# A two-layer mixer and feed-forward kernel: the token-major projections contracted half by half over four token tiles

## The chip, the cores and the metric

The kernel runs on the 8 cores of one Trainium2 chip, one batch row of 2048 tokens on each core, with no exchange between them. The metric is the device time in microseconds (us) of the slowest core, as the median of several runs. A profile is one profiled execution, read on its slowest core (core 4).

## What is computed

Each of two layers is a mixer and a feed-forward part, both with a residual:

```
h = rms_norm(x, pre_mix_norm)
z = h @ w_in                                  # 1024 -> 1932 columns
c_val, c_gate, p_in, s_u, s_v, q, kc, vc, ks, vs, kw, vw, g = split(z)
mix = concat(conv_group(c_val, c_gate), pool_group(p_in), sgu_group(s_u, s_v),
             nsa_group(q, kc, vc, ks, vs, kw, vw, g))       # attention: compressed, selected, window
x = x + rms_norm(mix @ w_out, post_mix_norm)
h = rms_norm(x, pre_ffn_norm)
x = x + rms_norm(square(relu(h @ ffn_w1)) @ ffn_w2, post_ffn_norm)
```

The change concerns `h @ w_in` for the columns that are wanted token by token: "A" is q, ks and kw (384 columns), which are rotated by position; "B" is s_v, vs, vw and g (396 columns). The other columns ("features") are computed channel by channel.

## The kernel before

**Units.** The work is cut into 8 units u = 0 to 7: two layers of four groups of 512 tokens. A unit has a mixer (head, compress, convolve, attend, tail) and then a feed-forward part (`feed`: w1 at L1103, w2 at L1120). The mixer of one unit runs interleaved with the feed-forward part of an earlier unit, matmul group by matmul group, since each engine executes one list of instructions in order. In that interleaving the head of units 2 to 7 lies among w2 matmuls of an earlier unit; the head of unit 1 lies among the attention of unit 0; the head of unit 0 stands alone.

**What sets the order.** `mixer_plan` lists the steps of a unit with estimated costs and turns them into begin and end times. Every engine's program is written as generators that yield such times (`mt` for the mixer, `ft` for the feed-forward part), and `merged` always runs the one with the smallest time. So a step's place in the list of each engine, the list of GpSimd (POOL) that issues the weight loads among them, follows from these planned times. The run itself is held together by semaphores alone.

**The head.** `head(u)` transposes the normed tokens of four tiles of 128 (L815), and VectorE and ScalarE copy the transposed tokens to `hT` (L1565, L1161): 8 blocks of 128 channels by 512 tokens. Then for A, and then for B, each token tile i is 8 matmuls (L831), one for each block of channels, into PSUM bank b0 + i. After the eighth, `pe_tok` is raised. VectorE rotates tile i of A (L1439 to L1591) and raises `dve_rope`; tile i of B, which writes the same bank, waits for that. ScalarE copies tile i of B out (L1173 to L1175) and raises `act_tok`; feature i, for i up to 3, writes the same bank and waits for that. The features follow (L851): nine of 8 matmuls each, `feat` 0 to 8.

**The weights.** A unit's mixer weights are 14 pieces. Pieces 0 and 1 are the first and second 512 channels of A, pieces 2 and 3 those of B, pieces 4 to 8 hold the features in pairs, 9 is for compress, and 10 to 13 are the output projection. They pass through four buffers, `wm`, in turn, so piece 4 (feat 0 and 1) goes where piece 0 was, piece 5 where piece 1 was, and so on. `load_wm` issues a piece's load from POOL (L655 to L665) when the last user of its buffer is done, and `PIECES` names that user: for pieces 0 and 1 it is tile 3 of A, for 2 and 3 tile 3 of B. POOL also issues the loads of the feed-forward weights, 512 KB each, into seven buffers `ws` (L781), and small copies for the convolution (L744). All these loads use one queue.

```
PIECES = [("A", 3), ("A", 3), ("B", 3), ("B", 3), ("feat", 1), ("feat", 3), ("feat", 5), ("feat", 7), ("feat", 8),
          ("hid", 0), ("out", 6), ("out", 6), ("out", 7), ("out", 7)]
def wm_time(u, k):                      # POOL's place for a load: when the user of its buffer is planned to end
    uu, kk = user(u, k)
    return mt(uu, *PIECES[kk], 1)
```

Of the kernel before, what the change touches and what calls it, by code (L numbers as in the profile page):

```python
# [73 lines left out]
def host_consts():  # L74
# [43 lines left out]
FEATS = [("gate", 0), ("val", 0), ("gate", 1), ("val", 1), ("kvc", 0), ("pool", 0), ("u", 0), ("pool", 1), ("u", 1)]  # L118
NF = len(FEATS)

PIECES = [("A", 3), ("A", 3), ("B", 3), ("B", 3), ("feat", 1), ("feat", 3), ("feat", 5), ("feat", 7), ("feat", 8),
          ("hid", 0), ("out", 6), ("out", 6), ("out", 7), ("out", 7)]
NPIECE = len(PIECES)
NWM = 4
# [62 lines left out]
def mixer_plan(u):  # L187
    g = u % NG
    ns = len(STEPS[g])
    rows = [(("hT", i), 0.6) for i in range(4)] + [(None, 3.5)]  # L190
    rows += [(("A", i), 1.3) for i in range(4)] + [(("B", i), 1.35) for i in range(4)]
    rows += [(("feat", n), 1.75) for n in range(5)] + [(("qk", k), 0.6) for k in range(3)]
    rows += [(("feat", n), 1.75) for n in range(5, 9)]
    rows += first_middle() if u == 0 else middle()
    turns = {LAST[g][b] + LAG for b in LAST[g] if b != (0, 1)}
    for n in range(ns + LAG):
        rows.append((("s", n), 0.6))
        if u == 0 and n == 3:
            rows += [(("sgu", 0), 0.9), (("sgu", 1), 0.9)]
        if n in turns:  # L200
            rows.append((None, 2.2))
        if 0 < u < NU - 1 and n - 1 in N1_SQ or u and n == CONV_AT[2]:
            rows.append((None, 1.0))
    rows += [(("ct", 0), 0.6), (None, 4.0), (("ot", 0), 0.6), (None, 1.0)]
    for n in range(8):
        rows += [(("out", n), 1.75), (None, 0.9 if n in (3, 5) else 0.0)]
    rows += [(None, 5.0)] + [(("hT2", i), 0.6) for i in range(4)] + [(None, 2.8)]
    return Plan(rows)


def first_middle():
    rows = [(None, 0.5), (("hid", 0), 4.0), (("conv", 0), 3.5), (("cw2", 0), 0.3), (("conv", 1), 3.5), (("sel", 0), 0.1), (("ckT", 0), 0.1), (None, 0.5)]
    rows += [(("cq", h), 0.3) for h in range(4)] + [(("pool", 0), 0.3), (("pool", 1), 0.3)]
    return rows + [(None, 1.0)] + [(("cp", h), 0.4) for h in range(4)] + [(None, 2.5)]
# [14 lines left out]
def joined(p):  # L229

    q = MIX[1].begin
    knots = [(0.0, mt(0, "s", 8)), (q["B", 0], mt(0, "s", 32)), (q["feat", 4], mt(0, "out", 2)), (q["feat", 5], mt(0, "out", 7, 2)),
             (q["hid", 0], 0.88), (1.0, 1.88)]
    for (p0, t0), (p1, t1) in zip(knots, knots[1:]):
        if p <= p1:
            return t0 + (t1 - t0) * (p - p0) / (p1 - p0)


def mt(u, name, k, after=0):

    p = MIX[u].end[name, k] if after else MIX[u].begin[name, k]
    return (joined(p) if u == 1 else u - 0.12 + p) + 1e-4 * after
# [23 lines left out]
def build_program(tables):  # L266
# [14 lines left out]
    with ExitStack() as st:  # L281
        def sb(name, shape, dt=F32):
            return st.enter_context(nc.sbuf_tensor(name, list(shape), dt))
# [7 lines left out]
        ps = st.enter_context(nc.psum_tensor("ps", [128, 8, 512], F32))  # L291
# [4 lines left out]
        hT = sb("hT", [128, 8, 512], BF16)  # L296
# [126 lines left out]
        pe_tok = signal("pe_tok")  # L423
# [20 lines left out]
        act_hT = signal("act_hT")  # L444
# [19 lines left out]
        dve_hT = signal("dve_hT")  # L464
        dve_rope = signal("dve_rope")
# [33 lines left out]
        T, A, V, G_ = nc.tensor, nc.scalar, nc.vector, nc.gpsimd  # L499
# [14 lines left out]
        def piece(u, k):  # L514
            if early(u, k):
                return fTflat[:, 2048 * ((k - 4) % 6):2048 * ((k - 4) % 6 + 1)]
            return wm[:, turn(u, k) % NWM, :]
# [118 lines left out]
        def pool_program():  # L636
            q = Queue(nc.gpsimd)
            dma = nc.gpsimd.dma_start

            def load_wm(u, k):  # L640
                l = u // NG
                if user(u, k) is not None:
                    uu, kk = user(u, k)
                    name, j = PIECES[kk]
                    if name in ("A", "B"):
                        q.wait_ge(*pe_tok.at(uu, name, j))
                    elif name == "feat":
                        q.wait_ge(*pe_feat.at(uu, j))
                    elif name == "hid":
                        q.wait_ge(*pe_cmp.at(uu, "hid"))  # L650
                    else:
                        q.wait_ge(*pe_out.at(uu, j))
                slot = piece(u, k)
                if k < 2:
                    t = dma(out=slot[:, 0:1536], in_=P["w_a"][l, k])  # L655
                elif k < 4:
                    t = dma(out=slot[:, 0:1584], in_=P["w_b"][l, k - 2])
                elif k < 8:
                    t = dma(out=slot, in_=P["w_feat"][l, k - 4])
                elif k < 9:  # L660
                    t = dma(out=slot[:, 0:1024], in_=P["w_feat"][l, 4, :, 0:1024])
                elif k < 10:
                    t = dma(out=slot, in_=P["cmp_w1"][l])
                else:
                    t = dma(out=slot, in_=P["w_out"][l, k - 10])  # L665
                t.then_inc(*piece_in(u, k).inc(u, k))

            def wm_time(u, k):
# [7 lines left out]
                uu, kk = user(u, k)  # L676
                return mt(uu, *PIECES[kk], 1)

# [113 lines left out]
        def pe_program():  # L792
            q = Queue(nc.tensor)

            def wait_wm(u, k):
                q.wait_ge(*piece_in(u, k).at(u, k))

            def head(u):
                l, g = divmod(u, NG)
                b0 = head_bank(u)  # L800
                qr = rotated(u)[1]

                for i in range(4):
# [10 lines left out]
                    for c in range(8):  # L814
                        t = T.transpose(psb[:, b0 + c // 2, (c % 2) * 512 + i * 128:(c % 2) * 512 + (i + 1) * 128],  # L815
                                        hn[:, i, c * 128:(c + 1) * 128], identb[:])
                    t.then_inc(*pe_hn.inc(u, "mix", i))

                for n, (name, wid) in enumerate((("A", 384), ("B", 396))):
                    for i in range(4):  # L820
                        yield mt(u, name, i)
                        if n == 0:
                            q.wait_ge(*dve_hT.at(u, "mix"))
                            q.wait_ge(*act_hT.at(u, "mix"))
                        else:
                            q.wait_ge(*dve_rope.at(u, i))
                        for c in range(8):
                            if c % 4 == 0:
                                wait_wm(u, 2 * n + c // 4)
                            w = piece(u, 2 * n + c // 4)[:, (c % 4) * wid:(c % 4 + 1) * wid]  # L830
                            t = T.matmul(ps[:, b0 + i, 0:wid], lhsT=hT[:, c, i * 128:(i + 1) * 128], rhs=w, start=(c == 0), stop=(c == 7))  # L831
                        t.then_inc(*pe_tok.inc(u, name, i))


                def feature(n):
# [22 lines left out]
                for k in range(3):  # L858
# [6 lines left out]
                    for i in range(4):  # L865
                        for a in range(2):
                            t = T.transpose(psb[0:64, b0 + 1 + k, a * 512 + i * 128:a * 512 + (i + 1) * 128], qr[:, i, 128 * k + 64 * a:128 * k + 64 * a + 64], identb[:])
# [1116 lines left out]
```

## Time and profile before

| | |
|---|---|
| median of 3 runs | 1654.78 us (1651.22 to 1657.05) |
| the profiled execution | 1653.6 us |
| its span on core 4, first to last instruction | 1652.5 us (the other cores: 1645.2 to 1651.3) |
| TensorE matmul (PE) busy | 1539.8 us, 93% |
| VectorE, ScalarE, GpSimd busy | 50%, 47%, 23% |
| queue of the weight loads (q0) | 58416 packets, 191.72 MB, 71.6% of 16 DMA engines' time |
| granted TensorE clock, mean of core 4 | 0.979 |

Busy times are of core 4. A matmul's row gives its modelled duration, which is longer than the distance to the next one, because matmuls are pipelined; the distance of starts tells what a stream of them costs. "Idle before" in brackets is the time in which the engine did nothing ahead of a row, with what ended it. A load's time is from its issue to its landing.

### The profile page before, as it was taken

What the parts mean: (1) busy time and instruction counts of PE and PEld (TensorE: products, weight loads), DVE (VectorE), ACT (ScalarE), POOL (GpSimd) and SP (SyncE); (2) the same over time, 40 slices, a digit from 0 to 9 for tenths busy, and PEclk for the clock granted to TensorE, in tenths of its full rate; (3) what the DMA queues carried; (4) which work ended last, traced back from release to release, by engine and by line L of the source; (5) the groups of instructions that cost most, each with busy time, mean ns of one, the idle gap of its engine ahead of it and who ended that gap; (6) DMA issues with size and microseconds to landing.
All of it is one profiled execution on the core that took longest, in us unless ns stands there. A gap on an engine that the chain in (4) does not pass through costs nothing.

```text
span 1652.5 us, 32986 instructions; the slowest of 8 cores (1645.2 to 1652.5 us)
## 1 busy us (share of the span) xinstructions
PE 1539.8 (93%) x10934; PEld 786.7 (48%) x11120; DVE 820.5 (50%) x1719; ACT 784.4 (47%) x1609; POOL 377.6 (23%) x893
## 2 busy tenths in 40 slices
PE   6588999999999999999999999999999989999997
PEld 3354454545544455454454444554454544544442
DVE  6565742477323773236744486155841467313612
ACT  3355475334753457633354336543476334764321
POOL 3123210142102421014221332014210142001110
PEclk9789999999999999999999999999999999999998
DMA  9889878999869999599999999989987899757993
GB/s 200 160 174 196 150 141 190 163 178 196 174 131 166 177 193 225 110 172 177 217 172 194 163 209 163 210 161 160 212 170 153 168 168 224 134 86 156 197 178 98
DMA packets 89830, 283.70 MB, mean 172 GB/s; under 512 B 13856, under 2 KB 21024, under 8 KB 89408
## 3 DMA queue, kind: packets, MB, share of 16 engines
q0 software_dynamic: 58416, 191.72, 71.6%
q1 hardware_dynamic: 30192, 89.53, 16.3%
q8 instruction: 94, 1.54, 0.4%
q14 instruction: 72, 0.59, 0.2%
q10 hardware_dynamic: 1056, 0.31, 0.1%
HBM read 433.29 MB, written 33.55 MB: 283 GB/s over the span
## 4 chain that ended last, share of the span: by engine, by line
PE 73%; DMA 9%; DVE 6%; issue 5%; ACT 4%; POOL 2%; DVEq 0%; ACTq 0%; POOLq 0%; SPq 0%
PE ps L1120 23%; PE ps L1103 21%; PE ps L1061 6%; PE ps L851 5%; PE ps L995 4%; DMA wm<-w_feat 3%; PE ps L831 3%; PE ps L1015 3%; DMA kwin<-sgu_b 3%; DMA ws<-ffn_w 2%; PE ps L993 2%; PE ps L942 2%; PE ps L897 1%; DVE ps L1813 1%; PE ps L1069 1%
## 5 line engine op out<-in xcount | busy, mean ns | idle before, releaser
L1120 PE MATMUL ps<-ws,fT 128*128 128x512 bf16 x1968 | 502.5, 381 | 8.7 <-DMA ws<-ffn_w 4.7
L1103 PE MATMUL ps<-hT,ws 128*128 128x512 bf16 x1970 | 498.0, 383 | 10.2 <-ACT fT L1360 3.2
L781 POOL DMA_DIRECT2D ws<-ffn_w x256 | 138.6, 542 | 953.6 <-PE ps L1120 548.3
L1281 ACT ACTIVATE PT<-ps 128x512 bf16<-128x512 f32 (+3 forms) x544 | 261.6, 493 | 121.5 <-PE ps L1015 97.9
L1103 PEld LDWEIGHTS ps<-hT,ws 128*128 128x128 bf16 x2048 | 177.5, 98 | 182.8 <-issue 21.3
L1120 PEld LDWEIGHTS ps<-ws,fT 128*128 128x128 bf16 x2048 | 179.9, 98 | 170.7 <-issue 10.2
L1869 DVE TENSOR_TENSOR fT<-yb 128x512 bf16<-128x512 f32 x200 | 137.4, 700 | 132.3 <-ACT yb L1360 131.8
L1360 ACT ACTIVATE yb<-ps 128x512 f32<-128x512 f32 x200 | 119.2, 597 | 172.3 <-PE ps L1103 157.3
L1015 PE MATMUL ps<-vaug,PT 128*128 128x65 bf16 x1648 | 138.2, 194 | 3.8 <-DVE RG L1782 3.7
L1015 PEld LDWEIGHTS ps<-vaug,PT 128*128 128x128 bf16 x1648 | 106.3, 98 | 64.4 <-issue 7.1
L851 PE MATMUL ps<-hT,wm 128*128 128x512 bf16 x493 | 116.7, 379 | 13.1 <-DMA wm<-w_feat 10.7
L995 PE MATMUL ps<-qx,kslc 96*128 96x512 bf16 (+3 forms) x320 | 112.1, 351 | 2.7 <-ACT PT L1281 2.2
L831 PE MATMUL ps<-wm,hT 128*128 128x396 bf16 (+1 forms) x512 | 97.4, 337 | 3.8 <-ACT hT L1161 3.4
L1776 DVE RECIPROCAL hden<-ps 128x8 f32<-128x8 f32 x32 | 6.6, 205 | 179.5 <-PE ps L1015 179.2
L851 PEld LDWEIGHTS ps<-hT,wm 128*128 128x128 bf16 x504 | 48.2, 98 | 74.0 <-issue 18.4
L1360 ACT ACTIVATE fT<-ps 128x512 f32<-128x512 f32 x56 | 33.5, 598 | 97.1 <-PE ps L1103 81.4
L993 PE MATMUL ps<-qx,kwin 96*128 96x512 bf16 (+3 forms) x224 | 68.4, 306 | 6.7 <-ACT PT L1281 4.2
L831 PEld LDWEIGHTS ps<-wm,hT 128*128 128x128 bf16 x512 | 50.2, 99 | 45.7 <-issue 9.6
L1446 DVE RECIPROCAL rsm<-stm 128x1 f32<-128x1 f32 x68 | 11.1, 163 | 121.0 <-ACT stm L1133 120.8
L997 PE MATMUL ps<-tri,identb 128*128 128x128 bf16 x256 | 57.3, 224 | 0.0
L744 POOL DMA_DIRECT2D RG<-gT x112 | 55.1, 502 | 9.1 <-DVE gT L1619 8.6
L1304 ACT ACTIVATE hT<-ps 128x1024 bf16<-128x1024 f32 x28 | 28.5, 1019 | 58.2 <-PE ps L1061 58.2
(268 smaller groups left out, 1913.1 us busy)
## 6 DMA issues: line engine op xcount, KB each, us to landing
ws<-ffn_w POOLq DMA_DIRECT2D x256, 512.0 KB, 11.5
xm<-x SPq DMA_DIRECT2D x32, 512.0 KB, 15.0
x_d<-xm SPq DMA_DIRECT2D x32, 512.0 KB, 7.3
xf<-x_d SPq DMA_DIRECT2D x32, 512.0 KB, 27.0
xm<-x_d SPq DMA_DIRECT2D x32, 512.0 KB, 19.2
wm<-w_feat POOLq DMA_DIRECT2D x28, 512.0 KB, 11.5
wm<-w_out POOLq DMA_DIRECT2D x28, 512.0 KB, 16.4
x_d<-xf SPq DMA_DIRECT2D x16, 512.0 KB, 11.1
```

The source lines that it names most:

```text
L781: dma(out=ws[:, n % NWS, :], in_=src).then_inc(*ws_in[n % NWS].inc(v, k))
L831: t = T.matmul(ps[:, b0 + i, 0:wid], lhsT=hT[:, c, i * 128:(i + 1) * 128], rhs=w, start=(c == 0), stop=(c == 7))
L851: t = T.matmul(ps[:, b0 + n % 4, :], lhsT=w, rhs=hT[:, c, :], start=(c == 0), stop=(c == 7))
L993: t = T.matmul(ps[:, n % 2, 0:ncol], lhsT=kwin[0:96, kt * 128:(kt + 1) * 128], rhs=qx[0:96, h, c0:c0 + ncol], start=True, stop=not (diag o ...
L995: t = T.matmul(ps[:, n % 2, 0:ncol], lhsT=kslc[0:96, kt * 128:(kt + 1) * 128], rhs=qx[0:96, h, c0:c0 + ncol], start=True, stop=not (diag o ...
L1015: t = T.matmul(ps[:, 2 + h % 2, c0:c0 + 65], lhsT=PT[:, N % NPT, (qt - qlo) * 128:(qt - qlo + 1) * 128], rhs=vaug[:, kt, br, :], start=(fi ...
L1061: t = T.matmul(ps[:, bank, :], lhsT=src[:, cc, i * 128:(i + 1) * 128], rhs=w, start=(c == 0), stop=(c == 7))
L1103: t = T.matmul(ps[:, 4 + n % 4, :], lhsT=w, rhs=hT2[:, c, :], start=(c == 0), stop=(c == 7))
L1120: t = T.matmul(ps[:, 4 + ti, :], lhsT=fT[:, s8 * 4 + c, ti * 128:(ti + 1) * 128], rhs=ws[:, slot, c * 512:(c + 1) * 512], start=(s8 == 0 a ...
L1281: A.activation(out=PT[:, N % NPT, 0:ncol], in_=ps[:, n % 2, 0:ncol], func=AF.Exp, scale=SCALE).then_inc(*act_p.inc(N))
L1360: A.activation(out=relu_out(v, n), in_=ps[:, 4 + n % 4, :], func=AF.Relu).then_inc(*act_relu.inc(v, n))
L1869: V.tensor_tensor(fT[:, n, :], r, r, op=ALU.mult).then_inc(*dve_f.inc(v, n))
```

## The change

Each of A and B is cut in two parts of 4 blocks of channels. Part one runs over all four token tiles with the first piece, part two over all four with the second. The plan has steps A1 and B1 for the first parts, each at half of the former cost, and `pe_tok` is raised after each part of each tile. A buffer of piece 0 (or 2) is now free after tile 3 of A1 (or B1), and the load that follows into it has its place there. The number of matmuls, their shapes and the bytes loaded stay the same.

```diff
-PIECES = [("A", 3), ("A", 3), ("B", 3), ("B", 3), ("feat", 1), ...
+PIECES = [("A1", 3), ("A", 3), ("B1", 3), ("B", 3), ("feat", 1), ...
...
-    rows += [(("A", i), 1.3) for i in range(4)] + [(("B", i), 1.35) for i in range(4)]
+    for name, cost in (("A", 0.65), ("B", 0.68)):
+        rows += [((name + "1", i), cost) for i in range(4)] + [((name, i), cost) for i in range(4)]
...
-    knots = [(0.0, mt(0, "s", 8)), (q["B", 0], mt(0, "s", 32)), ...
+    knots = [(0.0, mt(0, "s", 8)), (q["B1", 0], mt(0, "s", 32)), ...
...
-                    if name in ("A", "B"):
+                    if name in ("A1", "A", "B1", "B"):
                         q.wait_ge(*pe_tok.at(uu, name, j))
...
                 for n, (name, wid) in enumerate((("A", 384), ("B", 396))):
-                    for i in range(4):
-                        yield mt(u, name, i)
-                        if n == 0:
-                            q.wait_ge(*dve_hT.at(u, "mix"))
-                            q.wait_ge(*act_hT.at(u, "mix"))
-                        else:
-                            q.wait_ge(*dve_rope.at(u, i))
-                        for c in range(8):
-                            if c % 4 == 0:
-                                wait_wm(u, 2 * n + c // 4)
-                            w = piece(u, 2 * n + c // 4)[:, (c % 4) * wid:(c % 4 + 1) * wid]
-                            t = T.matmul(ps[:, b0 + i, 0:wid], lhsT=hT[:, c, i * 128:(i + 1) * 128], rhs=w, start=(c == 0), stop=(c == 7))
-                        t.then_inc(*pe_tok.inc(u, name, i))
+                    for part in range(2):
+                        for i in range(4):
+                            yield mt(u, name if part else name + "1", i)
+                            if n == 0:
+                                q.wait_ge(*dve_hT.at(u, "mix"))
+                                q.wait_ge(*act_hT.at(u, "mix"))
+                            else:
+                                q.wait_ge(*dve_rope.at(u, i))
+                            wait_wm(u, 2 * n + part)
+                            for c in range(4 * part, 4 * part + 4):
+                                w = piece(u, 2 * n + part)[:, (c % 4) * wid:(c % 4 + 1) * wid]
+                                t = T.matmul(ps[:, b0 + i, 0:wid], lhsT=hT[:, c, i * 128:(i + 1) * 128], rhs=w, start=(c == 0), stop=(c == 7))
+                            t.then_inc(*pe_tok.inc(u, name if part else name + "1", i))
```

Lines behind the plan move down by one in the changed file (L831 becomes L832).

**The loads, POOL, head of unit 2.** Each row is the issue of a load: L781 a feed-forward piece, L657 the pieces of B, L659 the features' pieces 4, 5, 6 and 7; the name in brackets is the semaphore that it waits for. Before:

```order
L781 DMA ws<-ffn_w 128x2048 [waits pe_w2]
L657 DMA wm<-w_b 128x1584 [waits pe_out]
L657 DMA wm<-w_b 128x1584
L781 DMA ws<-ffn_w 128x2048 [waits pe_w2] x4
L659 DMA wm<-w_feat 128x2048 [waits pe_tok]
L659 DMA wm<-w_feat 128x2048
L781 DMA ws<-ffn_w 128x2048 [waits pe_w2]
L659 DMA wm<-w_feat 128x2048 [waits pe_tok]
L659 DMA wm<-w_feat 128x2048
```

and with the change:

```order
L782 DMA ws<-ffn_w 128x2048 [waits pe_w2]
L658 DMA wm<-w_b 128x1584 [waits pe_out]
L658 DMA wm<-w_b 128x1584
L782 DMA ws<-ffn_w 128x2048 [waits pe_w2] x3
L660 DMA wm<-w_feat 128x2048 [waits pe_tok]
L782 DMA ws<-ffn_w 128x2048 [waits pe_w2]
L660 DMA wm<-w_feat 128x2048 [waits pe_tok] x2
L782 DMA ws<-ffn_w 128x2048 [waits pe_w2]
L660 DMA wm<-w_feat 128x2048 [waits pe_tok]
```

Piece 4 now stands ahead of a feed-forward load that it followed, and piece 6 ahead of the next one. The same holds in units 3, 5, 6 and 7; in unit 4 all loads keep their places, and in units 0 and 1 no feed-forward load stands between.

**The projections, PE, head of unit 2.** L831 (L832) is A with 384 and B with 396 columns, L1120 (L1121) the w2 matmuls among which they lie. Before, from the first tile of A to the first half tile of B:

```order
L831 MATMUL ps<-wm,hT 128x384 [waits dve_hT,act_hT,wm_in2]
L831 MATMUL ps<-wm,hT 128x384 x3
L831 MATMUL ps<-wm,hT 128x384 [waits wm_in3]
L831 MATMUL ps<-wm,hT 128x384 x3
L1120 MATMUL ps<-ws,fT 128x512 x4
L831 MATMUL ps<-wm,hT 128x384 x8
L1120 MATMUL ps<-ws,fT 128x512 x4
L831 MATMUL ps<-wm,hT 128x384 x8
L1120 MATMUL ps<-ws,fT 128x512 [waits ws_in2]
L1120 MATMUL ps<-ws,fT 128x512 x3
L831 MATMUL ps<-wm,hT 128x384 x8
L1120 MATMUL ps<-ws,fT 128x512 x4
```

and with the change, from the first tile of A1 to the start of the second part of A:

```order
L832 MATMUL ps<-wm,hT 128x384 [waits dve_hT,act_hT,wm_in2]
L832 MATMUL ps<-wm,hT 128x384 x3
L1121 MATMUL ps<-ws,fT 128x512 x2
L832 MATMUL ps<-wm,hT 128x384 x4
L1121 MATMUL ps<-ws,fT 128x512 x2
L832 MATMUL ps<-wm,hT 128x384 x4
L1121 MATMUL ps<-ws,fT 128x512 x2
L832 MATMUL ps<-wm,hT 128x384 x4
L1121 MATMUL ps<-ws,fT 128x512 x2
L832 MATMUL ps<-wm,hT 128x384 [waits wm_in3]
L832 MATMUL ps<-wm,hT 128x384 x3
L1121 MATMUL ps<-ws,fT 128x512 [waits ws_in2]
```

Runs of 8 projection matmuls and 4 of w2 have become runs of 4 and 2. Over the whole program PE's list has 96 rows more.

**The copies out, ACT, head of unit 1.** L1173 to L1175 copy a token tile of B out, L1292 the transposed convolution result and L1297 the attention result of unit 0. Before:

```order
L1173 ACTIVATE hn<-ps 128x256 [waits pe_tok,dve_gate]
L1174 CAST vaug<-ps 128x2x64
L1175 ACTIVATE gth<-ps 128x12
L1292 ACTIVATE vtok<-ps 128x2x2x128 [waits pe_ct,pe_sgu]
L1292 ACTIVATE vtok<-ps 128x2x2x128
L1297 CAST RG<-oacc 128x1024 [waits dve_oacc]
L1173 ACTIVATE hn<-ps 128x256 [waits pe_tok]
```

and with the change:

```order
L1293 ACTIVATE vtok<-ps 128x2x2x128 [waits pe_ct,pe_sgu]
L1293 ACTIVATE vtok<-ps 128x2x2x128
L1298 CAST RG<-oacc 128x1024 [waits dve_oacc]
L1174 ACTIVATE hn<-ps 128x256 [waits pe_tok,dve_gate]
L1175 CAST vaug<-ps 128x2x64
L1176 ACTIVATE gth<-ps 128x12
L1174 ACTIVATE hn<-ps 128x256 [waits pe_tok]
```

The first token tile has moved behind unit 0's copies; on VectorE the last attention sum of unit 0 has moved ahead of the first tile's statistics.

## Rows read from the trace of the kernel before

**Rows 1.** The page, busy time of the busiest engine, core 4.

```profile
PE 1539.8 (93%) x10934; PEld 786.7 (48%) x11120; DVE 820.5 (50%) x1719; ACT 784.4 (47%) x1609; POOL 377.6 (23%) x893
```

**Rows 2.** Waits of PE on core 4: us in total, times, longest us.

```profile
PE ps L851 <- DMA wm<-w_feat: 10.7, 9, 2.4
PE ps L942 <- DMA kwin<-sgu_b: 7.0, 1, 7.0
```

**Rows 3.** Timeline of PE, head of unit 2: start us, us, instruction, count, idle.

```profile
312.53 1.46 PE L831 MATMUL ps<-wm,hT 128*128 128x384 bf16 x8 [0.61 <-ACT hT L1161]
313.82 1.03 PE L1120 MATMUL ps<-ws,fT 128*128 128x512 bf16 x4
314.69 1.46 PE L831 MATMUL ps<-wm,hT 128*128 128x384 bf16 x8
...
328.94 0.81 PE L1120 MATMUL ps<-ws,fT 128*128 128x512 bf16 x3
331.34 1.89 PE L851 MATMUL ps<-hT,wm 128*128 128x512 bf16 x8 [1.59 <-DMA wm<-w_feat]
...
336.95 5.34 PE L851 MATMUL ps<-hT,wm 128*128 128x512 bf16 x23
```

**Rows 4.** Timeline of POOL, head of unit 2: the load issues.

```profile
310.73 0.53 POOL L781 DMA_DIRECT2D ws<-ffn_w  x1 [4.95 <-PE ps L1120]
317.55 0.53 POOL L781 DMA_DIRECT2D ws<-ffn_w  x1 [6.29 <-PE ps L1120]
321.02 1.06 POOL L659 DMA_DIRECT2D wm<-w_feat  x2 [2.94 <-PE ps L831]
```

**Rows 5.** Issues by window at 310.73, 317.55, 321.02 and 321.54: us to landing last.

```profile
ws<-ffn_w POOLq DMA_DIRECT2D x1, 512.0 KB, 14.6
...
ws<-ffn_w POOLq DMA_DIRECT2D x1, 512.0 KB, 10.2
...
wm<-w_feat POOLq DMA_DIRECT2D x1, 512.0 KB, 10.2
...
wm<-w_feat POOLq DMA_DIRECT2D x1, 512.0 KB, 12.9
```

**Rows 6.** Timeline of PE, units 3 to 7, where features wait for weights.

```profile
534.50 1.89 PE L851 MATMUL ps<-hT,wm 128*128 128x512 bf16 x8 [2.44 <-DMA wm<-w_feat]
...
746.94 5.34 PE L851 MATMUL ps<-hT,wm 128*128 128x512 bf16 x24 [0.42 <-DMA wm<-w_feat]
...
756.27 1.89 PE L851 MATMUL ps<-hT,wm 128*128 128x512 bf16 x8 [0.54 <-DMA wm<-w_feat]
...
932.62 1.89 PE L851 MATMUL ps<-hT,wm 128*128 128x512 bf16 x8 [2.38 <-DMA wm<-w_feat]
...
1125.43 1.89 PE L851 MATMUL ps<-hT,wm 128*128 128x512 bf16 x8 [1.56 <-DMA wm<-w_feat]
...
1325.89 1.89 PE L851 MATMUL ps<-hT,wm 128*128 128x512 bf16 x8 [1.27 <-DMA wm<-w_feat]
```

**Rows 7.** Windows: us, busy of PE, PEld, DVE, ACT, POOL, clock, DMA share, GB/s.

```profile
96.00:102.00 6.00, 4.97 (x21) 2.22 (x22) 3.05 (x8) 3.09 (x5) 0.00 (x0) 0.50 1.02 210
...
312.50:329.00 16.50, 16.37 (x90) 8.94 (x93) 5.34 (x23) 3.05 (x10) 2.12 (x4) 1.00 1.04 167
```

**Rows 8.** Timeline of DVE and ACT, head of unit 2.

```profile
314.86 0.25 DVE L1591 TENSOR_TENSOR PT<-PT 128x96 bf16<-128x96 f32 x1
...
322.88 1.28 ACT L1173 ACT_TABLE_LOAD   x1 [10.60 <-PE ps L831]
...
324.60 0.20 ACT L1175 ACTIVATE gth<-ps 128x12 f32<-128x12 f32 x1
...
329.41 0.58 ACT L1370 COPY fT<-ps 128x512 f32<-128x512 f32 x1 [2.01 <-PE ps L1120]
```

**Rows 9.** Timeline of PE, unit 1: output projection of unit 0.

```profile
123.30 0.59 PE L1061 MATMUL ps<-fT,vtok 128*128 128x512 bf16 x2 [1.93 <-DVE nsaT L1805]
```

**Rows 10.** Waits of PE on core 7.

```profile
PE ps L851 <- DMA wm<-w_feat: 7.0, 7, 2.8
```

**Rows 11.** Span and mean granted clock by core.

```profile
core 7: 1650.6 us, clock 0.977
```

More of the change, by code:

```diff
@@ L119 @@
 NF = len(FEATS)
-PIECES = [("A", 3), ("A", 3), ("B", 3), ("B", 3), ("feat", 1), ("feat", 3), ("feat", 5), ("feat", 7), ("feat", 8),
+PIECES = [("A1", 3), ("A", 3), ("B1", 3), ("B", 3), ("feat", 1), ("feat", 3), ("feat", 5), ("feat", 7), ("feat", 8),
           ("hid", 0), ("out", 6), ("out", 6), ("out", 7), ("out", 7)]
@@ L231, in joined @@
     q = MIX[1].begin
-    knots = [(0.0, mt(0, "s", 8)), (q["B", 0], mt(0, "s", 32)), (q["feat", 4], mt(0, "out", 2)), (q["feat", 5], mt(0, "out", 7, 2)),
+    knots = [(0.0, mt(0, "s", 8)), (q["B1", 0], mt(0, "s", 32)), (q["feat", 4], mt(0, "out", 2)), (q["feat", 5], mt(0, "out", 7, 2)),
              (q["hid", 0], 0.88), (1.0, 1.88)]
```

## Prediction, written before the changed kernel ran

> **What bounds the kernel.** I read the page first. TensorE (PE) is busy for 93% of the span and the next engine for 50% [rows 1], so only time in which PE stands still can be taken out, and a cost counts where it makes PE stand still. Then the waits of PE: the longest one inside the units is L851, the features, on the load of their weights, 10.7 us in 9 waits [rows 2]. The reader should next see in the timeline of PE where it falls: in unit 2 the projections and the w2 matmuls run without a break until the four w2 matmuls that begin at 328.94, and then PE is idle for 1.59 us until 331.34, where feature 0 begins [rows 3]. The same wait stands at feature 0 of units 3 to 7 with 2.44, 0.42, 2.38, 1.56 and 1.27 us [rows 6].
>
> Why is the load late? POOL issues it at 321.02, released by PE's L831, that is by the last tile of A [rows 4]. It takes 10.2 us [rows 5] and lands at 331.2, a tenth ahead of PE's restart. What takes so long is the line of loads in front. The DMA engines are busy for the whole head (share 1.04) [rows 7], and the loads land in the order of their issue: the feed-forward load of 310.73 at 325.3 (14.6 us), that of 317.55 at 327.8 (10.2), piece 4 at 331.2, piece 5, issued at 321.54, at 334.4 (12.9) [rows 4, 5]. So a load costs 2.4 to 3.4 us of the line, and it is a place in the line, more than the moment of issue, that sets a landing.
>
> **The change, part by part.**
>
> *Earlier release of piece 4.* 8 projection matmuls take 313.82 − 312.53 = 1.29 us and 4 of w2 take 314.69 − 313.82 = 0.87 us [rows 3]. Part A1 is 16 of the former with 6 of the latter among them: 2.58 + 1.3 = 3.9 us. It ends near 316.4, so the load is issued near 316.6 in place of 321.02, ahead of the feed-forward load of 317.55. POOL's order agrees: it moved past that load. Taking that load's place, piece 4 follows the landing at 325.3 by one spacing of the line: 327.7 to 328.7. PE asks for it when the four w2 matmuls are done, at 328.94 + 0.87 = 329.8. That is a margin of 1.1 us or more, and the 1.59 us go. In units 3, 5, 6 and 7 the load moves past one feed-forward load too, and one place (2.4 to 3.4 us) is as much as their waits or more: 2.44 + 2.38 + 1.56 + 1.27. With unit 2 this is 9.24 us. In unit 4 the order of loads is the same as before, so I leave its 0.42 us, and the 0.54 us at 756.27 [rows 6], where they are.
>
> *Earlier release of piece 6.* The nine waits make 10.7 us [rows 2]; less 9.24 and the 0.96 of unit 4, 0.5 us are left, waits at feature 4 in other units. Piece 6 moves up by one load as well. I take all of it: 9.24 + 0.5 = 9.7 us.
>
> *The feed-forward loads that are passed* land one place later, about 3.4 us. They fill a ring of seven buffers, and the loads of this stretch are the w1 pieces that come after the whole w2 stage; in unit 2 w1 has not begun at 336.95 [rows 3]. I cost this at nothing; if that cover were gone it would be 3.4 us each.
>
> *Piece 5 keeps its place.* It lands at 334.4 and is first used at 336.95 [rows 3, 5], 2.5 us later. With PE 1.59 us earlier 0.9 is left. In unit 3 PE comes 2.44 us earlier, and nothing may be left. Given back: 0 to 1 us; I take 0.5.
>
> *Same matmuls, shorter runs.* The runs of 8 and 4 become runs of 4 and 2, 96 more rows in PE's list. What a change of run costs is visible: 1.29 us for 8 matmuls of 384 columns and 0.87 for 4 of 512 are 161 and 217 ns each, and 384 to 512 has the same ratio, so nothing is left over for the change. I take 0. The upper end comes with the second rival below.
>
> *Rotation.* Tile i of B writes the bank from which tile i of A is rotated. Now the A tiles end 4 + 2 matmuls (1.08 us) apart, and tile 3 of B1 follows the last A tile after three half tiles of B1 and w2 matmuls: at least 3 x 0.65 + 0.43 = 2.4 us. The rotation of the first tile of unit 2 ended at 314.86 + 0.25 = 315.11, 1.3 us after that tile's matmuls (313.82) [rows 3, 8]. 2.4 against 1.3: nothing in units 2 to 7. In unit 0, where no w2 matmuls stand between, some tenths may be lost, ahead of a 7.0 us wait of the convolution on a load of constants [rows 2], which doesn't depend on it: nothing.
>
> *Token copies.* Feature 0 also waits until ScalarE has copied out tile 0 of B. That took from 322.88 to 324.80, 1.92 us with the table load [rows 8]. Tile 0 now ends 12 projection and 6 w2 matmuls before the end of B, about 1.94 + 1.30 = 3.2 us, and two w2 matmuls follow B: ready 1.7 us early. Nothing.
>
> *Unit 1.* Its head lies among the attention of unit 0. Before, the first token copy and its statistics stood ahead of unit 0's last attention sum, and PE waited 1.93 us for what comes of that sum (123.30) [rows 9]. Now the sum goes first. The gain is at most these 1.93 us; the loss is at most one table load with a tile's copy, 1.92 us [rows 8], if feature 0 waits for copies that now start late. I take a gain of 1.0, nearer to the row that shows the wait than to the one that only bounds it.
>
> **Sum.** Core 4: −9.7 + 0.5 − 1.0 = −10.2 us of its 1652.5 us: 1642.3. But the metric is the slowest core, and others wait less: core 7 has 7.0 us of such waits in a span of 1650.6 [rows 10, 11]; leaving it 0.5 for unit 4 and the same other terms, it ends at 1650.6 − 6.5 − 0.5 = 1643.6, and so becomes the slowest. 1643.6 and the 1.1 us around the span (1653.6 − 1652.5) are 1644.7, against 1653.6 for this execution, 8.9 less. That execution is 1.2 us below the median of the runs, 1654.78, so against the median I forecast **1646 us**, −0.5%. For this mechanism 1641 to 1651 is its own range: u1's bound and all of 0.5 on the fast side, half of the 9.7 lost on the other.
>
> **Rivals.**
>
> *The wait moves to the next load.* The line of loads is full through the head (share 1.04 [rows 7]) and the change brings no byte less: piece 4 earlier means another load later. If PE, ahead by 2 us, then meets piece 5 or 7, or a later feed-forward load, at the same moment as before, most of the gain is given back: 1653 us. For it: piece 5's 2.5 us. Against: the loads that are pushed back are needed only in w1.
>
> *The clock falls among the short runs: slower.* Place: the heads of units 2 to 7. Price: at 96 to 102 us, with PE busy for 4.97 of 6.00 us in short pieces, the granted clock was 0.50, the 1.2 GHz level [rows 7]; 6 us at half speed lose 3 us. One such fall in each of six heads loses 18 us, and 18 − 8.8 gives 1664 us. It decides from 1.5 us lost per head, where the gain is eaten. Against: in unit 2's head, among runs of 8 and 4 over four banks, the clock was 1.00 [rows 7], and PE idles less with the change, not more. The Trainium skill speaks for this rival, in "TensorE: Matmul & The Clock Gate", section "A second HAM failure mode: psum-queue depth-cycling": a bf16 kernel that cycled through PSUM banks paused between its groups of matmuls often enough for the clock to fall and recover over and over. The change doubles how often the banks are cycled through; by that rule the time would be this rival's 1664, by the row at 312.50 it is the forecast.
>
> *ScalarE or VectorE late.* If copies of w2 results (0.58 us at 329.41 [rows 8], and as much again for their squares) stand twice ahead of tile 0's copy, the 1.7 us of margin become −0.7 in each of six heads, 4 us; with a loss of 1.9 instead of a gain of 1.0 in unit 1, 7 us: 1653.
>
> *It doesn't do what it says.* POOL works its list in order. Where a feed-forward load ahead of piece 4 is itself late, as in unit 4's order, the earlier release gains nothing: 1654.8. The order excludes that place for five of six units.
>
> **How the numbers follow.** About 5 us (0.3%) can be told from no change, so faster means below 1649.8 and slower above 1659.8. Forecast 0.50 (faster 0.46, same 0.04); wait moved 0.20 (0.05, 0.14, slower 0.01); clock 0.10 (all slower); late engines 0.15 (0.05, 0.08, 0.02); nothing done 0.05 (same). That makes faster 0.56, same 0.31, slower 0.13. The range takes in the forecast's 1641 to 1651 and the two rivals at 1653 and the one at 1654.8 with a us to spare, and leaves out the clock's 1664 and the tails: 1641 to 1656.
>
> **What would show it.** Right: no idle time at feature 0 of units 2, 3, 5, 6 and 7 and some 0.4 us left in unit 4; piece 4 issued some 4 us after A1's start and landed before the last w2 run ends; "L851 <- w_feat" near 1 us in PE's waits; matmul distances in the heads unchanged. Wrong: the same wait at feature 2 or in w1; a clock below 1.00 in a head; features that wait for `act_tok`, or tiles of B1 for `dve_rope`; a wait at the projections' weights, which the change asks for in another order.

## The result and the profile after

The changed kernel takes 1644.32 us (median of 6 runs) where the kernel before took 1653.19 beside it: a ratio of 0.9936, with a 95% interval of 0.9915 to 0.9957, that is 0.64% faster; the medians differ by 8.9 us. The forecast was 1646 us, range 1641 to 1656. Measured once more ("again" below), the ratio was 0.9946 (0.9932 to 0.9960). Ratios and mean spans here are of undisturbed runs alone, since now and then a run of any of these kernels was lengthened by a lower clock on half of the chip; one run of a_only with two cores at a clock of some 0.96 (1668.54 us) is counted all the same, and without it the mean span of a_only is −4.5 ± 1.4 us.

The profiled run took 1643.82 us; its slowest core is now core 6. First the spans of that core and of the core that was slowest before:

```profile
core 4: 1637.3 us, clock 0.979
...
core 6: 1642.7 us, clock 0.977
```

Then the waits of PE on core 6 (line, what it waited for: us in total, times, longest), which answer to [rows 2, 10]:

```profile
PE ps L943 <- DMA kwin<-sgu_b: 4.5, 1, 4.5
...
PE ps L852 <- ACT gth L1176: 1.9, 2, 1.5
...
PE ps L852 <- DMA wm<-w_feat: 1.3, 2, 0.9
```

The features' wait for weights, 4.0 to 10.7 us per core before, is 1.3 us here and 0.0 to 1.7 on the other cores. What is left on core 6 are two waits in unit 4, as forecast. A new one of 1.5 us stands at L852 for ScalarE's token copies (`gth`). The timeline of PE at the head of unit 2, to be held against [rows 3] (start, us, instruction, idle in brackets):

```profile
309.39 0.81 PE L832 MATMUL ps<-wm,hT 128*128 128x384 bf16 x4 [0.61 <-ACT hT L1162]
310.03 0.59 PE L1121 MATMUL ps<-ws,fT 128*128 128x512 bf16 x2
310.47 0.81 PE L832 MATMUL ps<-wm,hT 128*128 128x384 bf16 x4
...
326.02 0.59 PE L1121 MATMUL ps<-ws,fT 128*128 128x512 bf16 x2
326.45 1.89 PE L852 MATMUL ps<-hT,wm 128*128 128x512 bf16 x8
...
332.06 5.34 PE L852 MATMUL ps<-hT,wm 128*128 128x512 bf16 x23
```

Feature 0 begins at 326.45 without idle time ahead of it: 17.06 us after the first matmul of A, against 331.34 − 312.53 = 18.81 before [rows 3]. Four projection matmuls and two of w2 take 310.47 − 309.39 = 1.08 us, half of the 2.16 that 8 and 4 took. The issues of POOL in the same head, against [rows 4], and under them three of these loads by window (those of 307.59, 313.99 and 318.31): us to landing last, as in [rows 5]:

```profile
307.59 0.53 POOL L782 DMA_DIRECT2D ws<-ffn_w  x1 [4.95 <-PE ps L1121]
313.99 0.53 POOL L660 DMA_DIRECT2D wm<-w_feat  x1 [5.87 <-PE ps L1121]
314.51 0.54 POOL L782 DMA_DIRECT2D ws<-ffn_w  x1
318.31 0.54 POOL L660 DMA_DIRECT2D wm<-w_feat  x1 [3.27 <-PE ps L832]
```

```profile
ws<-ffn_w POOLq DMA_DIRECT2D x1, 512.0 KB, 11.3
...
wm<-w_feat POOLq DMA_DIRECT2D x1, 512.0 KB, 7.8
...
wm<-w_feat POOLq DMA_DIRECT2D x1, 512.0 KB, 9.4
```

Piece 4 is issued at 313.99, ahead of the feed-forward load of 314.51, and lands at 321.8, 4.6 us before PE asks for it. The feed-forward load ahead of it took 11.3 us, piece 5 (318.31) 9.4. Three of the heads of units 2 to 7 (window: us, busy times, clock, DMA share, GB/s), for [rows 7]:

```profile
309.40:326.00 16.60, 16.49 (x90) 8.94 (x93) 4.89 (x22) 2.93 (x11) 2.66 (x5) 1.00 1.04 166
508.00:525.00 17.00, 16.95 (x93) 9.12 (x94) 4.92 (x22) 2.95 (x10) 2.48 (x6) 1.00 1.04 166
...
1293.80:1311.00 17.20, 17.09 (x94) 9.21 (x95) 4.81 (x23) 2.95 (x10) 2.99 (x6) 1.00 1.03 165
```

The clock is 1.00 in all six heads, and the DMA engines are about as full as before (1.02 to 1.04).

Where did the time come from? In the mean of the eight cores the stretch from the first A matmul to feature 0, worked out from the starts in both traces, is shorter by 0.64, 1.91, 1.03, 1.03 and 1.16 us in units 2, 3, 5, 6 and 7: 5.8 us. From A to the last matmul of feature 8 it is shorter by 0.80, 2.00, 1.42, 1.40 and 1.22 us: 6.8 us, since waits at feature 4 are gone too. Unit 1's stretch from A to feature 8 is shorter by 1.7. Unit 4's is some 0.6 us longer, as feature 5 there waits by that much more for VectorE (`qx`). These make 7.9 of the 8.7 us by which the mean span of the two profiled runs differs; the rest is spread thin.

### The profile page after: what moved, and what is told of

It is laid out like the page before. It is cut to its first block, busy times and chain, and to the rows that moved or that the text cites. A ratio compares the mean times of both kernels' runs of the same rounds, so it can differ in the third digit from the quotient of the medians.

```text
span 1642.7 us, 33001 instructions; the slowest of 8 cores (1637.3 to 1642.7 us)
## 1 busy us (share of the span) xinstructions
PE 1542.3 (94%) x10934; PEld 787.6 (48%) x11120; DVE 820.0 (50%) x1719; ACT 782.6 (48%) x1609; POOL 380.2 (23%) x893
## 4 chain that ended last, share of the span: by engine, by line
PE 81%; DVE 5%; DMA 5%; issue 4%; ACT 3%; POOL 1%; DVEq 0%; ACTq 0%; POOLq 0%; SPq 0%
PE ps L1104 24%; PE ps L1121 24%; PE ps L1062 6%; PE ps L852 5%; PE ps L832 4%; PE ps L996 4%; PE ps L1016 3%; DMA kwin<-sgu_b 3%; PE ps L994 2%; PE ps L943 2%; DMA wm<-w_feat 1%; PE ps L998 1%; PE ps L898 1%; PE ps L816 1%; DVE ps L1814 1%
## 5 line engine op out<-in xcount | busy, mean ns | idle before, releaser
L1121 PE MATMUL ps<-ws,fT 128*128 128x512 bf16 x1968 | 510.1, 381 | 9.9 <-DMA ws<-ffn_w 5.8
L1121 PEld LDWEIGHTS ps<-ws,fT 128*128 128x128 bf16 x2048 | 180.0, 98 | 167.9 <-issue 12.1
L852 PE MATMUL ps<-hT,wm 128*128 128x512 bf16 x491 | 115.9, 379 | 5.6 <-DVE qx L1627 1.9
L832 PE MATMUL ps<-wm,hT 128*128 128x396 bf16 (+1 forms) x512 | 105.5, 337 | 3.9 <-ACT hT L1162 3.6
L852 PEld LDWEIGHTS ps<-hT,wm 128*128 128x128 bf16 x504 | 48.6, 98 | 64.5 <-issue 7.2
L832 PEld LDWEIGHTS ps<-wm,hT 128*128 128x128 bf16 x512 | 49.7, 99 | 50.1 <-issue 9.8
## 6 DMA issues: line engine op xcount, KB each, us to landing
ws<-ffn_w POOLq DMA_DIRECT2D x256, 512.0 KB, 11.2
x_d<-xf SPq DMA_DIRECT2D x16, 512.0 KB, 10.2
```

The lines of the kernel that those rows point to most:

```text
L852: t = T.matmul(ps[:, b0 + n % 4, :], lhsT=w, rhs=hT[:, c, :], start=(c == 0), stop=(c == 7))
L1121: t = T.matmul(ps[:, 4 + ti, :], lhsT=fT[:, s8 * 4 + c, ti * 128:(ti + 1) * 128], rhs=ws[:, slot, c * 512:(c + 1) * 512], start=(s8 == 0 a ...
```

## The experiments

For each kernel three numbers: the ratio to the kernel before on the same chip; the **mean span**, that is the spans of all eight cores, averaged over the undisturbed runs, against the same for before on that chip (it averages out much of a single core's scatter: core 4 of the kernel before spans 1645.8 to 1656.3 us in 12 runs); and the features' waits for weights, by the waits of each core's profile, as a mean over the cores. Intervals are 95%.

| kernel | projections | loads 4 and 6 | ratio | mean span, us | feature waits, us |
|---|---|---|---|---|---|
| before | full tiles | behind | 1 | 0 | 6.6 |
| late | halves | both behind | 0.9983 (0.9971–0.9995) | −3.0 ± 1.0 | 6.3 |
| a_only | halves | 4 ahead | 0.9977 (0.9950–1.0004) | −4.2 ± 1.5 | 3.8 |
| b_only | halves | 6 ahead | 0.9968 (0.9959–0.9978) | −4.7 ± 1.1 | 4.5 |
| place | full tiles | both ahead, late release | 0.9949 (0.9934–0.9963) | −8.0 ± 0.8 | 1.2 |
| again (the change) | halves | both ahead | 0.9946 (0.9932–0.9960) | −9.3 ± 1.7 | 1.0 |
| c675 | halves, costs of before | both ahead | 0.9931 (0.9906–0.9955) | −9.7 ± 1.2 | 1.7 |
| u1 | halves in unit 1 | behind | 0.9986 (0.9971–1.0001) | −1.8 ± 1.2 | 7.5 |
| b136 | full tiles, shifted costs | behind | 0.9991 (0.9977–1.0005) | −2.0 ± 1.1 | 7.1 |
| best | halves in unit 1 | both ahead, late release | 0.9930 (0.9906–0.9954) | −10.0 ± 1.3 | 2.1 |
| quarters | quarters | both ahead | 1.0033 (1.0018–1.0049) | +5.4 ± 1.8 | 0.3 |
| consts | halves | both ahead | 0.9932 (0.9919–0.9945) | −11.2 ± 1.2 | 0.7 |

### The order of the matmuls or the order of the loads? (late, place)

The change does two things that can be had apart. "late" keeps its matmuls, but has the loads released, and planned, as before:

```diff
-PIECES = [("A1", 3), ("A", 3), ("B1", 3), ("B", 3), ...
+PIECES = [("A", 3), ("A", 3), ("B", 3), ("B", 3), ...
```

> The matmul order of the change with the loads of before: pieces 0 and 2 count as used until tile 3 of A and of B, so the features' loads stand behind the same feed-forward load as before. Theory 1 (the place of the load in the line): the waits of the features on their weights come back, 4 to 10 us per core against 0 to 2 with the change, and the time is 1651 to 1653 us, before's less the 0.5 to 1 us of unit 1. Theory 2 (the order of the matmuls itself, shorter runs and other gaps, brings the gain): the time stays within 1 us of the changed kernel's, near 1644.

"place" is the kernel before with POOL's order of the change; the release stays with the last full tile:

```diff
                 uu, kk = user(u, k)
+                if u >= 2 and k in (4, 6):
+                    return mt(u, "A" if k == 4 else "B", 1, 1)
                 return mt(uu, *PIECES[kk], 1)
```

> The matmul order of before with the loads in the order of the change: pieces 4 and 6 of units 2 and on stand ahead of the feed-forward load, but are still released only by tile 3 of A and B, so that the feed-forward load behind them is issued some 3.5 us late. Theory 1 (a place in the line sets the landing, not the moment of issue): piece 4 of unit 2, issued near 321, lands near 328 in place of 331.2, the features' waits fall to 0 to 2 us per core, and the time is 1644 to 1647 us. Theory 2 (the moment of release): piece 4 lands where it did, the waits stay at 4 to 10 us per core, and the time is 1651 to 1654 us. Theory 3 (the held-up feed-forward loads are then late themselves): the features' waits go, but w1 or w2 waits for its weights, 1649 to 1655 us.

Late won 3.0 us and its features wait as before, 6.3 us in the mean of the cores and 8.0 on its slowest core, core 1:

```profile
PE ps L852 <- DMA wm<-w_feat: 8.0, 6, 3.1
```

Place won 8.0 us with before's matmuls, and its waits are 1.2 us. So the order of the loads brings the greater part, by theory 1 of both. POOL, loads by window (at 322.63, then 323.67) and PE of place on its slowest core, core 4, unit 2:

```profile
322.63 0.53 POOL L659 DMA_DIRECT2D wm<-w_feat  x1 [9.76 <-PE ps L833]
323.15 0.54 POOL L783 DMA_DIRECT2D ws<-ffn_w  x1
323.67 0.56 POOL L659 DMA_DIRECT2D wm<-w_feat  x1
```

```profile
wm<-w_feat POOLq DMA_DIRECT2D x1, 512.0 KB, 7.9
...
wm<-w_feat POOLq DMA_DIRECT2D x1, 512.0 KB, 13.5
```

```profile
314.14 1.46 PE L833 MATMUL ps<-wm,hT 128*128 128x384 bf16 x8 [0.61 <-ACT hT L1163]
...
331.20 1.89 PE L853 MATMUL ps<-hT,wm 128*128 128x512 bf16 x8
...
337.31 5.34 PE L853 MATMUL ps<-hT,wm 128*128 128x512 bf16 x24 [0.34 <-DMA wm<-w_feat]
```

Piece 4 is issued 322.63 − 314.14 = 8.49 us after A's first matmul, the same 8.49 as before (321.02 − 312.53 [rows 3, 4]), but takes 7.9 us in place of 10.2 [rows 5], since one load fewer stands in front. Feature 0 begins 17.06 us after A, to the hundredth as with the change. Nothing was issued earlier; only the place in the line differs. (The Trainium skill, "DMA: Bandwidth & Descriptors", section "Two DMAs through the same engine are not ordered", has the descriptors in one queue of one DMA engine start in order; these landings agree.) The feed-forward load behind piece 4 was held until 323.15, and no wait for `ws` appeared in units 2 and 3: theory 3 falls. The price is a thinner margin: piece 5 now takes 13.5 us and features 2 and 3 wait 0.34 us for it, where the change has 4 us to spare.

Late's 3.0 us with unchanged feature waits needed an explanation; u1, b136 and c675 follow it up.

### Is one early load enough? (a_only, b_only)

Each releases one of the two early, by `("B", 3), ("B", 3)` or `("A", 3), ("A", 3)` in `PIECES`.

> Early release for piece 0 alone, pieces 2 and 3 as before. By the prediction's sum the early load of piece 4 is worth 9.2 us of core 4 and that of piece 6 only 0.5, so the time is 0 to 1 us above the changed kernel's: 1644 to 1645.5, with waits of features 4 and 5 of up to 0.5 us more per core. Rival (both releases count about alike, since the loads share a line): half the gain is lost, 1648 to 1650 us.

> The counterpart of the run with early release for piece 0 alone: here piece 2 alone is free early, so that piece 6 moves ahead of its feed-forward load and piece 4 stays behind its own. Theory 1 (the two releases hold only together: with one early, PE meets the other late load; piece 4 alone left 3.9 us of feature waits per core and won 4.2 us in the mean span): feature 0 keeps its waits, 4 to 7 us per core, feature 4 has none, and the mean span is 3 to 5 us below before, the ratio 0.997 to 0.999. Theory 2 (the releases add up, so that this run shows what the first one lacked, some 5 us beyond the 3.0 of the run without early release): 7 to 8 us below before, 0.995.

Both won little more than late: 1.2 us and 1.7 us by the differences of the table, each about as large as its uncertainty, against 6.3 for both together; the sum of the two falls short of that by 3.4 ± 2.2. PE of a_only on its slowest core, core 0, unit 5, then of b_only on core 7, units 3 and 6 (features 0, 1 and 4; features 0 and 1; feature 0):

```profile
928.54 1.89 PE L852 MATMUL ps<-hT,wm 128*128 128x512 bf16 x8
931.56 1.89 PE L852 MATMUL ps<-hT,wm 128*128 128x512 bf16 x8
...
939.51 1.89 PE L852 MATMUL ps<-hT,wm 128*128 128x512 bf16 x7 [2.17 <-DMA wm<-w_feat]
```

```profile
531.16 1.89 PE L852 MATMUL ps<-hT,wm 128*128 128x512 bf16 x8 [1.59 <-DMA wm<-w_feat]
534.18 1.89 PE L852 MATMUL ps<-hT,wm 128*128 128x512 bf16 x8
...
1120.88 1.89 PE L852 MATMUL ps<-hT,wm 128*128 128x512 bf16 x8 [1.94 <-DMA wm<-w_feat]
```

With piece 4 alone early, feature 0 starts on time and PE waits 2.17 us at feature 4 instead; with piece 6 alone early, feature 0 waits as before. The eight cores together say the same: in the heads of units 2, 3, 5, 6 and 7, by the idle times in the traces and per core, PE waits for feature weights

- in late 4.6 us at feature 0 and 0.8 at feature 4,
- in a_only 0.0 and 3.4,
- in b_only 3.9 and 0.0,
- with the change 0.0 at both.

In both runs the theory that the terms add up falls: the first expected 0 to 1 us above the change and got some 5, and b_only, expected by the rival at 7 to 8 us below before, came out at 4.7. The wait that was taken away at feature 0 was in front of another one, three quarters as long (3.4 of 4.6 us), of which only 0.8 us showed while feature 0 was late.

### How short may the runs be? (quarters)

Each half is cut once more, to runs of 2 projection matmuls; the loads keep the change's places.

```diff
-                    for part in range(2):
+                    for part in range(4):
+                        step = name + ("1", "2", "3", "")[part]
...
-                            for c in range(4 * part, 4 * part + 4):
+                            for c in range(2 * part, 2 * part + 2):
```

> Each half cut once more: parts of 2 blocks of channels, runs of 2 projection matmuls, 192 more waits and signals of PE, the loads at the same places. Theory 1 (the length of a run costs nothing): within 1.5 us of the changed kernel, 1643 to 1646, the granted clock of the cores 0.977 to 0.981 and the distance of two projection matmuls of 384 columns still 161 ns. Theory 2 (shorter runs over the banks bring the clock down or cost a fixed time for each run): 1650 us and more, with a clock below 1.00 in the heads of units 2 to 7.

It is slower than before by 0.33%, 13 us above place in the mean span. That is the time of theory 2, but neither of its causes shows: the clock is 1.00 in the heads of units 2 to 7 on all cores, and four projection matmuls in two runs still take 1112.27 − 1111.62 = 0.65 us. The weights were hardly late (0.3 us). The window of unit 6's head on core 7, the first rows of PE there, the waits of core 7, and PE ahead of feature 0 of unit 6:

```profile
1112.00:1129.20 17.20, 17.02 (x93) 8.77 (x92) 3.79 (x20) 1.11 (x1) 2.64 (x5) 1.00 1.03 167
```

```profile
1111.62 0.81 PE L834 MATMUL ps<-wm,hT 128*128 128x384 bf16 x4
1112.27 0.59 PE L1123 MATMUL ps<-ws,fT 128*128 128x512 bf16 x2
```

```profile
PE ps L854 <- ACT gth L1178: 5.0, 7, 1.3
...
PE ps L834 <- DVE PT L1594: 3.1, 10, 0.5
PE ps L834 <- DVE fT L1594: 0.8, 2, 0.4
```

```profile
1129.28 0.50 PE L834 MATMUL ps<-wm,hT 128*128 128x396 bf16 x2
1130.27 1.89 PE L854 MATMUL ps<-hT,wm 128*128 128x512 bf16 x8 [0.49 <-ACT gth L1178]
```

Now the tiles end so close together that feature 0 waits for ScalarE's copy of tile 0 (5.0 us in 7 waits; 1.9 in 2 with the change, none in place) and tiles of B wait for the rotation (3.9 us in 12, none in place). These idle times are some 9 us of the 13. By the starts in the profiled runs, the stretches from A to feature 0 of all eight units are 10.8 us longer than place's in the mean of the cores, 3.6 of them in unit 0, where no w2 matmuls stand between the tiles; the mean spans of these two runs differ by 11.8. The prediction's margin of 1.7 us for the token copies is real with halves, and used up with quarters.

### What else moved? (u1, b136, c675, again)

Two parts of the change lie outside the heads of units 2 to 7. In unit 1 the copies swap places with unit 0's attention; u1 has the halves there alone. And eight half tiles of B at 0.68 are planned at 5.44 where four full ones at 1.35 made 5.40: the planned times of all that follows shift, and a dozen pairs of w1 and w2 matmuls change places between other steps of units 2 to 7. b136 has this shift alone, c675 the change without it:

```diff
-    rows += [(("A", i), 1.3) for i in range(4)] + [(("B", i), 1.35) for i in range(4)]
+    rows += [(("A", i), 1.3) for i in range(4)] + [(("B", i), 1.36) for i in range(4)]
```

```diff
-    for name, cost in (("A", 0.65), ("B", 0.68)):
+    for name, cost in (("A", 0.65), ("B", 0.675)):
```

> The kernel before with the half order in unit 1 alone, at before's planned times elsewhere and before's loads. The prediction took 1.0 us for unit 1 (from 1.93 gained to 1.92 lost). In the traces of all kernels with the half order the stretch of unit 1 from feature 0 to feature 8 is 1.5 to 1.6 us shorter. If this is unit 1's own gain: 1 to 2 us below before in the mean span, 1653 to 1654 us where before takes 1655. If it is given back at the end of unit 1's stretch or comes from unit 0's half order: within 0.5 us of before.

> The kernel before with one number changed: a tile of B is planned at 1.36 instead of 1.35, so that four tiles of B take the same planned time as the change's eight half tiles at 0.68. Heads, loads and release are as before; some dozen pairs of w1 and w2 matmuls between the attention steps of units 2 to 7 change places. Theory 1 (what the late run won, 3.0 us in the mean of the cores' spans, comes mostly from these shifted planned times): 1.5 to 2.5 us below before in the mean span, waits of the features on their weights unchanged at some 7 us per core, and 1652 to 1653.5 us where before takes 1655. Theory 2 (it comes from unit 1 and the order in the heads alone): within 0.5 us of before.

> The changed kernel with half a tile of B planned at 0.675 instead of 0.68, which gives back the planned times of before everywhere outside the heads. Theory 1 (the shifted times are worth something by themselves): 1 to 2.5 us above the changed kernel in the mean span (1639.5 there), a time of 1645 to 1647 us. Theory 2 (they are worth nothing): 1639 to 1640 in the mean span, 1644 us.

> The changed kernel once more, unedited, so that it stands beside the next two kernels on one chip. If the first measurement holds: 0.992 to 0.996 of before, and 8 to 10 us below before in the mean of the cores' spans. If the shifted planned times matter (they alone won 2.0 us in the mean span on the kernel before, and nothing between the run at 0.675 and the one that joined all parts), it lies a further 1 to 2 us below the 9.7 us that the run at 0.675 won.

u1 won 1.8 ± 1.2 us in the mean span, as its unit's stretch says (the traces have it 1.5 us shorter from A to feature 8). In its ratio this can't be told from nothing, as in b136's. b136 won 2.0 ± 1.1 in the mean span, for 0.01 in a planned cost, which is the size that its theory 1 expected. In the change the same shift can't be told from nothing: without it c675 lies 9.7 ± 1.2 us below the kernel before on its chip, with it again lies 9.3 ± 1.7 below on another. Theory 2 holds for c675 in that sense; its own figures (1641.5 us in the mean span, 1646.9 in time) are those of theory 1, but the kernel before is 2.8 us slower on that chip too (1651.2 against 1648.4 in the mean span). u1's and b136's gains are of the size of late's, without being proven to be its parts; why b136's is not found again in the change stays open.

### Versions beyond the change (best, consts)

"best" joins halves in unit 1, place's loads and the shifted costs. "consts" is the change with the convolution's constants ahead of the attention's tables in POOL's first loads:

```diff
                 q.wait_ge(*dve_const.at("zeros"))
+                dma(out=peT[:].rearrange("p l k -> p (l k)"), in_=P["cmp_pe"].rearrange("p l k -> p (l k)")).then_inc(*param_in.inc())
+                dma(out=w2kv[:], in_=P["cmp_w2"]).then_inc(*param_in.inc("all"))
+                layer(0)
                 dma(out=kslc[64:96, :], in_=C["c_ebig"]).then_inc(*mask_in.inc())
...
-                layer(0)
                 yield from together(*[work(u) for u in range(NU)])
```

> The parts that the runs so far speak for, together: the half order in unit 1 alone, the loads of pieces 4 and 6 of units 2 on in the change's places but released by the full tiles, and the planned times of the change. If the parts add up: place's 1640.5 us in the mean span less 1 to 1.5 of unit 1 and 1.5 to 2 of the planned times, 1637 to 1638.5, and a time of 1641 to 1643 us, 1 to 3 below the changed kernel; no waits of the features on their weights in any unit. If the planned times or unit 1 gain nothing beside the early loads: 1644 to 1647 us, as place alone.

> The changed kernel with the convolution's constants of layer 0 (and the two small parameters of compress) loaded ahead of the four tables of the attention, some 0.4 MB of other loads fewer in front of sgu_b. The convolution of unit 0 waits for sgu_b by 4.5 us on the slowest core (7.0 in the prediction's rows). If that load bounds it: the wait is 1 to 3 us shorter, and the time 1 to 2 us (0.1%) below the changed kernel on the same chip, which the times may just not tell apart and the mean span may. If the shifted copies or ScalarE follow right behind: the wait changes its name, the time stays.

best lies where the change lies: −10.0 ± 1.3 in the mean span, against −9.7 ± 1.2 of c675 on the same chip and −9.3 ± 1.7 of the change on another. If its parts added up, it was to lie 2 to 3.5 us beyond place's 8.0, at −10 to −11.5; −10.0 is at the edge of that, so whether they add up isn't shown. Its features still wait 2.1 us for weights, where none was expected. consts has the largest gain of the study, 0.9932 beside the change's 0.9946, 1641.2 to 1644.4 us against 1642.9 to 1645.9, and 1.9 ± 1.6 us less in the mean span; best and c675, on another chip, have the same ratio. Waits at the convolution, core 6 of the change run again, and of consts:

```profile
PE ps L943 <- DMA kwin<-sgu_b: 6.6, 1, 6.6
```

```profile
PE ps L943 <- DMA RG<-gT: 2.5, 1, 2.5
```

On core 6 the wait was longer than on most. In the mean of the cores it fell from 4.5 to 2.7 us, and on most of them it now ends with the shifted copies (`RG`) instead: both of its expected outcomes, one after the other.

## Why the prediction came out as it did

- **Bound and mechanism: right.** The features' waits were the time to be won, and the place in the line sets the landing. place shows it without any earlier issue. The forecast landing, 327.7 to 328.7, came out at 324.9 when the change's 321.8 is moved by the two A starts (309.39 and 312.53): better than forecast, since the load ahead took 11.3 us instead of 14.6.
- **Piece 4's 9.24 us on core 4, piece 6's 0.5: the total right, the split wrong.** The step that failed is "0.5 us are left, waits at feature 4". It read a wait's price from its idle time while an earlier wait stood in front of it: with piece 4 alone early, feature 4 waits 3.4 us per core where late has 0.8. a_only and b_only each won some 1 to 2 us, both together 6.3: the rival "the wait moves to the next load" is what happens with piece 4 alone, and the early piece 6 is what prevents it. In the mean of the eight cores the heads gave 6.8 us; core 4's 9.24 was the largest of the eight, and the sum came out because the text took core 7's 6.5 for the slowest core. That part is luck.
- **Piece 5's give-back of 0.5: in the wrong unit, and mostly less.** In units 2 and 3, which the text named, it costs nothing: in unit 2 it lands at 318.31 + 9.4 = 327.7, 4.3 us before feature 2 asks for it (332.06). It shows at feature 2 of unit 5, with 0.17 and 0.21 us on two cores of the change's profile and up to 0.77 us when it ran again (core 5):

```profile
927.98 5.34 PE L852 MATMUL ps<-hT,wm 128*128 128x512 bf16 x24 [0.77 <-DMA wm<-w_feat]
```

- **Unit 4: right.** 0.42 + 0.54 were to stay; 0.86 and 0.46 did on core 6.
- **Passed feed-forward loads at nothing: as far as the runs show, right.** No wait for `ws` appeared behind the heads of units 2 and 3, neither with the change nor in place, where such a load is held until piece 4's release. Waits of 1.1 to 2.9 us for `ws` in w1 of unit 4, near 810 us, are there on three cores; but late and u1, with before's loads, show them too (0.5 to 2.1 us), so it doesn't take the moved loads to make them.
- **Shorter runs at nothing: right for halves,** with 1.08 us for 4 + 2 matmuls and a clock of 1.00; by the Trainium skill's rule on cycling through banks ("TensorE: Matmul & The Clock Gate", section "A second HAM failure mode: psum-queue depth-cycling") the clock would have fallen, and neither here nor in quarters did a head of units 2 to 7 show that.
- **Rotation and token copies at nothing in units 2 to 7: right,** but nearer the edge than the text sounds: quarters crosses it.
- **Unit 1's 1.0 us: undersized.** The 1.93 us at the output projection [rows 9] are gone, and feature 0 now waits 1.47 us for the copies, as the other bound said. By these two alone some 0.5 us would be left, but the stretch wins 1.7 (and u1 1.8 ± 1.2 in the mean span). The text left out the short waits of unit 0's attention for ScalarE (`PT`) that stood in this stretch, 0.9 us per core; with the change, and in u1, no core has any there. One of them before, and PE after (core 6):

```profile
106.31 0.32 PE L995 MATMUL ps<-qx,kslc 96*128 96x384 bf16 x1 [0.53 <-ACT PT L1281]
```

```profile
116.44 1.67 PE L852 MATMUL ps<-hT,wm 128*128 128x512 bf16 x7 [1.47 <-ACT gth L1176]
...
120.54 0.59 PE L1062 MATMUL ps<-fT,vtok 128*128 128x512 bf16 x2 [0.25 <-issue]
```

- **Not in the text at all:** that the costs of 0.68 shift the plan elsewhere. Alone it moved the mean span by 2.0 us, in the change by nothing that the runs can tell.

The slowest core was to end at 1643.6 and ended at 1642.7. That core 4 came out 15 us shorter than before, not 10, is inside the scatter of one core's span. The fast end of the range, 1641, doesn't follow from the two terms named for it: 1646 less 0.93 for unit 1 and less the 0.5 given back is 1644.6, and the result lies 0.3 us below that.

## What to carry to other kernels

When loads share a full line, count places, not moments: moving an issue ahead of one that has time to spare wins a place, even if nothing is released sooner. A wait behind another wait has no visible price; before costing the second load at its idle time, move the first one away on paper and look at what PE meets next. And cut work into rounds over tiles only as far as the engines that copy the results out can follow: halves cost nothing here, quarters 13 us more than full tiles with the same loads.

## What the runs showed of the hardware

A load of 512 KB took 7.8 us to land in the head of unit 2 with the change and 14.6 in that of the kernel before, both at a DMA share of 1.04; the same load, issued at the same moment after A, took 10.2 us behind one more load and 7.9 without it. PE in runs of 2, 4 or 8 projection matmuls per bank kept its clock at 1.00 in the heads of units 2 to 7. And a planned cost changed by 0.01 (0.7%), which moves a dozen pairs of matmuls to other places and adds none, moved the mean span by 2.0 ± 1.1 us.
